# Three pairs of weight sums held in on-chip memory, a block's combinations moved up, constant rows loaded in the merge

**Trace summary.** One profiled execution on the slowest core, in us unless ns is written; L12 is line 12 of the kernel. 1 busy time (PEld: TensorE's weight loads), 2 busy tenths in 40 slices (PEclk: granted clock), 3 DMA queues, 4 the chain that ended last, 5 costly groups with the idle time before them and its releaser, 6 DMA issues. The chain is left out here.

```text
span 1451.3 us, 27942 instructions
## 1 busy us (share of the span) xinstructions
PE 1397.2 (96%) x10628; PEld 1258.7 (87%) x10628; DVE 879.4 (61%) x1426; ACT 629.7 (43%) x1216; POOL 537.1 (37%) x776
## 2 busy tenths in 40 slices
PE   7999989999999999899999999999999998999998
PEld 5999877777777686577889999999999998999998
DVE  6421576666564655565439877666776655454685
ACT  6733645554454554543334433322333223444452
POOL 5213967755655551011101333444333445100052
PEclk9999999999999999999999999999999999999999
DMA  6113557778767664522321445455445547767773
GB/s 191 45 49 90 154 168 220 220 239 242 245 187 223 212 193 146 187 88 74 103 82 59 122 127 157 150 153 152 147 139 153 154 153 231 228 186 244 234 248 115
DMA packets 233103, 236.08 MB, mean 163 GB/s; under 512 B 25395, under 2 KB 164475, under 8 KB 232932
## 3 DMA queue, kind: packets, MB, share of 16 engines
q1 hardware_dynamic: 232970, 234.31, 52.3%
HBM read 184.20 MB, written 50.14 MB: 161 GB/s over the span
## 5 line engine op out<-in xcount | busy, mean ns | idle before, releaser
L636 POOL TENSOR_TENSOR k_page<-k_page,q_bc 128x256 f32<-128x256 f32 x256 | 183.7, 750 | 139.0 <-DMA k_page<-in_cache_fox_k 104.2
L1256 PE MATMUL PS<-ht_hi,w_hi 128*128 128x344 f32 x576 | 194.3, 337 | 3.9 <-POOL w_lo L606 3.7
L1256 PE MATMUL PS<-ht_hi,w_lo 128*128 128x344 f32 x576 | 184.8, 321 | 0.0
L1256 PE MATMUL PS<-ht_lo,w_hi 128*128 128x344 f32 x576 | 184.7, 321 | 0.0
L2714 PE MATMUL PS<-act_hi,wd_hi 128*128 128x258 f32 x616 | 140.8, 287 | 10.0 <-DVE act_lo L2524 7.7
L855 ACT ACTIVATE probs<-probs,stat 128x256 f32<-128x256 f32 (+7 forms) x128 | 98.5, 771 | 97.1 <-DVE stat L1109 96.5
L2714 PE MATMUL PS<-act_hi,wd_lo 128*128 128x258 f32 x616 | 138.8, 284 | 0.0
L2714 PE MATMUL PS<-act_lo,wd_hi 128*128 128x258 f32 x616 | 138.8, 284 | 0.0
L1256 PEld LDWEIGHTS PS<-ht_hi,w_hi 128*128 128x128 f32 x576 | 109.3, 190 | 30.3 <-issue 21.3
L2662 PE MATMUL PS<-ht_hi,wgu_hi 128*128 128x258 f32 x608 | 122.6, 283 | 0.0
L2662 PE MATMUL PS<-ht_lo,wgu_hi 128*128 128x258 f32 x608 | 122.5, 283 | 0.0
(11 more groups left out here) (304 smaller groups left out, 3424.9 us busy)
## 6 DMA issues: line engine op xcount, KB each, us to landing
b_dram<-conv SPq DMA_DIRECT2D x77, 258.0 KB, 3.0
k_page<-in_cache_diff_k SPq DMA_DIRECT2D x64, 256.0 KB, 2.9
k_page<-in_cache_fox_k SPq DMA_DIRECT2D x64, 256.0 KB, 3.3
v_page<-in_cache_diff_v SPq DMA_DIRECT2D x64, 256.0 KB, 3.0
v_page<-in_cache_fox_v SPq DMA_DIRECT2D x64, 256.0 KB, 3.4
act_raw<-b_dram SPq DMA_DIRECT2D x55, 258.0 KB, 3.0
w_raw<-in_w_in SPq DMA_DIRECT2D x24, 512.0 KB, 4.5
wgu_raw<-in_w_gate SPq DMA_DIRECT2D x22, 512.0 KB, 4.5
```

The costliest lines, as they stand in the source:

```text
L636: ins = pool.tensor_tensor(kpage[:, g % 2, c:c + PIECE], kpage[:, g % 2, c:c + PIECE], qbc[:, c:c + PIECE], ALU.mult)
L1256: ins = pe.matmul(PS[:, z_bank(c), 0:THIRD], b[:, k, :], a[:, k, third(i)], start=(k == 0 and p == 0), stop=(k == KC - 1 and p == 2))
```

**Starting point.**

| what | before |
|---|---|
| median of three runs | 1453.96 us |
| the profiled execution's own time | 1453.38 us |
| its span in the trace | 1451.3 us |
| PE (TensorE matmul) busy | 1397.2 us, 96% |
| DVE (VectorE) busy | 879.4 us, 61% |
| ACT (ScalarE) busy | 629.7 us, 43% |
| POOL (GpSimd) busy | 537.1 us, 37% |
| DMA, share of 16 engines | 52.3% |
| granted TensorE clock, mean | 0.993 |

**Computes.**

```python
D_MODEL = 1024; SEQ = 1024; D_FF = 2816     # and 8 sample rows: 1032 tokens
def _conv_ffn(x, prev, pre_g, w_gate, w_up, conv_w, conv_b, w_down, post_g):
    h = _rmsnorm(x, pre_g)
    g = h @ w_gate
    u = h @ w_up
    gp = jnp.concatenate([prev.astype(g.dtype), g], axis=1)
    c = conv_b
    for j in range(CONV_W):
        c = c + conv_w[j] * gp[:, j:j + S]
    a = jax.nn.gelu(c, approximate=True) * u
    out = a @ w_down
    return x + _rmsnorm(out, post_g), gp[:, -(CONV_W - 1):]
```

**Change tried.** Three parts. The rows of constants and the weights of block 1 are loaded by `merge`, behind its last transposes, where `ffn` began with these loads. In the block `PLAIN`, the first with seven products, VectorE calls `combine(f, U2)` ahead of the low part of the token sum and of the weight sums, and the other combinations go between the steps that used to precede them. The weight sums of pairs 8, 9 and 10 are no longer loaded in late chunks, summed, stored and loaded again: whole rows are loaded into `kept`, summed in place by GpSimd, and read there by ScalarE and VectorE in four of the runs.

```diff
 # merge, SyncE
             for n in range(2):
                 sp.wait_ge(x2_stored[n], 16 * ((NS + 1 - n) // 2))
+            sp.wait_ge(t_done, h_batch[NS - 1] + 2)
+            for q in range(2):
+                load_ffn(sp, 1, q)
+            load_constants(sp)
 # ffn
-    LATE_CHUNKS = 4 * NP - 2 * (FC - PLAIN - 1)
+    KEPT = 3
+    STORED = NP - KEPT
+    kept = view(place.at(4 * KC * TOK + 8 * D, "wd_kept", KEPT * 4 * WIDE), q=KEPT, m=4, c=WIDE)
+    is_kept = lambda n: LEFT[n // NP][0] is not None and n % NP >= STORED
+    def left_raw(n):
+        return kept[:, n % NP - STORED, LEFT[n // NP][0], :] if is_kept(n) else w_raw2[n % NW][:, :]
 # ffn, SyncE
+            def load_kept(q, i):
+                if i == 0 and q >= 2:
+                    sp.wait_ge(s_in[q % 2], S_BASE + 64 * STORED + 32 * (q // 2))
+                k = STORED + q
+                sp.dma_start(kept[:, q, 2 * i:2 * i + 2, :].rearrange("p m c -> p (m c)"), io["w_down"][(2 * k + i) * P:(2 * k + i + 1) * P, :]).then_inc(s_in[q % 2], 16)
-            sp.dma_start(rows_in[0:2 * DB, :], ...).then_inc(rows_ready, 16)
...
-            for up in range(2):
-                load_weights(sp, 1, up)
-            sp.wait_ge(evac_done, evacs(FC - 1, GATE2))
+            sp.wait_ge(prod_done, prods(FC - 1, 6))
             for s in range(3, STEPS):
-                for c in late_chunks:
-                    if s == late_load(c) + 2:
-                        store_chunk(c)
-                    if s == late_load(c):
-                        load_chunk(c)
+                if s >= 4 and s % 2 == 0 and s < 4 + 4 * KEPT:
+                    load_kept((s - 4) // 4, (s - 4) // 2 % 2)
                 if s == 9:
                     store_act(FC - 1)
-                if s == 11:
+                if s == 13:
                     store_sums(FC - 1)
-                if s == 13:
+                if s == 15:
                     store_last_sum(FC - 1)
 # ffn, GpSimd
                 if f == FC - 1:
-                    for c in late_chunks[:4]:
-                        left_sums(c)
+                    kept_sums(0)
                 right_sums(f)
-            for c in late_chunks[4:]:
-                left_sums(c)
+            for q in range(1, KEPT):
+                kept_sums(q)
 # ffn, VectorE
                 if f == PLAIN:
+                    combine(f, U2)
                     dve.wait_ge(t_hi_done, 4)
                     dve.tensor_tensor(ht_lo[b12], t1_raw, high(b12), ALU.subtract).then_inc(t_step, 1)
                 if PLAIN <= n < FC:
                     sums(n)
-                if f >= PLAIN:
+                if f > PLAIN:
                     combine(f, U2)
...
+                if f == PLAIN:
+                    combine(f, U3)
                 if f:
                     multiply(f - 1)
+                if f == PLAIN:
+                    combine(f, UP2)
                 if n < FC:
                     low_parts(n, 1)
...
+                if f == PLAIN:
+                    combine(f, UP1)
```

More of the change, by code:

```diff
@@ L1644, in merge, with load_constants @@
     io["row_loads"] = [n + 16 * len(range(s, NS, 2)) * (s < 2) for s, n in enumerate(row_loads)]
+    rows_in, g_rows, io["rows_ready"] = place.at(R_T, "rows_in", FF), place.at(R_T + 4 * 3 * 4 * HALF, "g_rows", P), sem("rows_ready")
+    def load_constants(sp):
+        for at, src in ((slice(0, 2 * DB), io["state_ffn_conv"].rearrange("b j n -> (b j) n")), (slice(2 * DB, 2 * DB + 3), io["conv_w"]),
+                        (slice(2 * DB + 3, 2 * DB + 4), io["conv_b"])):
+            sp.dma_start(rows_in[at, :], src).then_inc(io["rows_ready"], 16)
+        sp.dma_start(g_rows[0:KC, :], io["ffn_post_g"].rearrange("a (d p) -> (a d) p", p=P)).then_inc(io["rows_ready"], 16)
     with nc.Block() as block:
@@ L1916, in ffn @@
     R_LEFT = R_SMALL + 2944 + 2 * (4 * HALF + 16)
-    LATE_CHUNKS = 4 * NP - 2 * (FC - PLAIN - 1)
-    sum_at = [R_SMALL + 2944, R_B + 31072, R_B + 28992, R_B + 31072]
+    KEPT = 3
+    STORED = NP - KEPT
     w_at = lambda n: R_LEFT + 8 * WIDE * n if n < 3 else R_SETS + SET_BYTES + 8 * WIDE * (n - 3)
@@ L1926, in ffn @@
     b_raw = [place.at(b_at(n) + 4 * HALF + 16, "act_raw", HALF) for n in range(NB)]
-    chunk = [view(place.at(at, "wd_sums", 4 * P), m=4, c=P) for at in sum_at]
+    chunk = [view(place.at(at, "wd_sums", 4 * P), m=4, c=P) for at in (R_SMALL + 2944, R_B + 31072)]
+    kept = view(place.at(4 * KC * TOK + 8 * D, "wd_kept", KEPT * 4 * WIDE), q=KEPT, m=4, c=WIDE)
     OS = 4
@@ L1948, in ffn @@
     sum_done = io["logf_in"][0]
[L1949 to L1952, removed]
+    chunks_of = lambda f: range(2 * (f - PLAIN - 1), 2 * (f - PLAIN)) if PLAIN < f <= PLAIN + 2 * STORED else range(0)
     W_BASE, S_BASE, SUM_BASE = 16 * MAPS // 4, 16 * DB * PAGES, 8 * DB * PAGES
     pair_step = sem("pair_step")
-    rows_ready, cst_t, cst_done, zeroed = map(sem, ["rows_ready", "cst_t", "cst_done", "zeroed"])
+    rows_ready = io["rows_ready"]
+    cst_t, cst_done, zeroed = map(sem, ["cst_t", "cst_done", "zeroed"])
     plain_done, plain_evac, prod_done, act_done, evac_done = map(
@@ L2009, in ffn @@
     left_of = lambda s: s if s < 7 * NP else s - 2 * NP
+    is_kept = lambda n: LEFT[n // NP][0] is not None and n % NP >= STORED
+    left_load = lambda n: sum(not is_kept(m) for m in range(n))
     bank_of = lambda r, d: (6, 2, 0, 4)[d] if r < FULL else (2, 3, 0, 1)[d]
@@ L2084, in load_left @@
                 which, i, j = LEFT[p]
-                if n >= 4:
-                    sp.wait_ge(w_in[n % 4], W_BASE + 16 * (n // 4))
+                q = left_load(n)
+                if q >= 4:
+                    sp.wait_ge(w_in[q % 4], W_BASE + 16 * (q // 4))
                 if n < 3:
@@ L2093, in load_left @@
                 if n == NP:
[L2094 to L2098, removed]
+                    for c in range(2):
+                        sp.wait_ge(s_stored[c], S_BASE + 16 * 2 * STORED)
                 src = io["w_down"][(2 * k + i) * P:(2 * k + i + 1) * P, j * WIDE:(j + 1) * WIDE] if which is None else s_dram[which, k]
-                sp.dma_start(w_raw2[n % NW][:, :], src).then_inc(w_in[n % 4], 16)
+                sp.dma_start(w_raw2[n % NW][:, :], src).then_inc(w_in[q % 4], 16)
             def load_right(s):
@@ L2144, in load_chunk @@
                     src = io["w_down"][(2 * k + i) * P:(2 * k + i + 1) * P, :].rearrange("p (j c) -> p j c", j=2)[:, :, q * P:(q + 1) * P]
-                    sp.dma_start(chunk_of(c)[:, 2 * i:2 * i + 2], src).then_inc(s_in[c % 2], 16)
+                    sp.dma_start(chunk[c % 2][:, 2 * i:2 * i + 2], src).then_inc(s_in[c % 2], 16)
             def store_chunk(c):
@@ L2149, in store_chunk @@
                 sp.wait_ge(sum_done, SUM_BASE + 4 * c + 4)
-                sp.dma_start(s_dram[:, k, :, q * P:(q + 1) * P].rearrange("m p c -> p m c"), chunk_of(c)).then_inc(s_stored[c % 2], 16)
+                sp.dma_start(s_dram[:, k, :, q * P:(q + 1) * P].rearrange("m p c -> p m c"), chunk[c % 2]).then_inc(s_stored[c % 2], 16)
+            def load_kept(q, i):
[3 more added lines that the diff above has]
+                sp.dma_start(kept[:, q, 2 * i:2 * i + 2, :].rearrange("p m c -> p (m c)"), io["w_down"][(2 * k + i) * P:(2 * k + i + 1) * P, :]).then_inc(s_in[q % 2], 16)
             def load_x2(t):
@@ L2192, in _ @@
             left = 3
-            sp.wait_ge(evac_done, evacs(FC - 1, GATE2))
+            sp.wait_ge(prod_done, prods(FC - 1, 6))
             for s in range(3, STEPS):
-                for c in late_chunks:
-                    if s == late_load(c) + 2:
-                        store_chunk(c)
-                    if s == late_load(c):
-                        load_chunk(c)
+                if s >= 4 and s % 2 == 0 and s < 4 + 4 * KEPT:
+                    load_kept((s - 4) // 4, (s - 4) // 2 % 2)
                 if s == 9:
                     store_act(FC - 1)
-                if s == 11:
-                    store_sums(FC - 1)
                 if s == NP - 1:
@@ L2206, in _ @@
                 if s == 13:
+                    store_sums(FC - 1)
+                if s == 15:
                     store_last_sum(FC - 1)
@@ L2212, in _ @@
                 while left < 7 * NP and left <= (s if s < 3 * NP else 3 * NP + (s - 3 * NP) * 3 // 2 if s < 5 * NP else 6 * NP + (s - 5 * NP) // 2):
-                    load_left(left)
+                    if not is_kept(left):
+                        load_left(left)
                     left += 1
@@ L2245, in left_sums, with kept_sums, combine_left @@
             def left_sums(c):
-                a11, a21, a12, a22 = (chunk_of(c)[:, m] for m in range(4))
                 n = SUM_BASE + 4 * c
                 pool.wait_ge(s_in[c % 2], S_BASE + 32 * (c // 2 + 1))
+                combine_left(chunk[c % 2], n)
+            def kept_sums(q):
+                pool.wait_ge(s_in[q % 2], S_BASE + 64 * STORED + 32 * (q // 2 + 1))
+                combine_left(kept[:, q], SUM_BASE + 16 * STORED + 4 * q)
```

(18 more changed lines are left out.)

**Predicted.** The prediction took TensorE to bound the MLP. Gains of 2, 3.6 and 6 us made 11.6 us, taken as 10 with some given back to new waits: 1444 us, range 1439 to 1451.

**After the run.** Change in run time: -0.58%.

The changed kernel takes 1446.02 us (median of four runs, 1442.63 to 1446.56), the kernel before beside it 1454.35 us (1453.07 to 1454.81). The ratio is 0.9942, with a 95% interval from 0.9927 to 0.9957: 8.3 us by the medians.

A forecast was written before the change was run, and what follows sets the result against it.

The forecast's parts named there:

- terms of 2, 3.6 and 6 us: Predicted gains at the MLP's start, the first block of seven products and the down product's start, together 11.6 us.
- The loads in the merge: Start of the MLP: earlier loads end TensorE's 1.1 us wait for constants' rows; with half the clock's loss, about 2 us.
- The clock's loss at the constants: Start of the MLP: clock near 0.83 for ten microseconds, about 1.7 us of work lost, half counted as gain.
- The order of the combinations: First block of seven products: U2 first removes a 2.5 us wait and 1.1 us of clock, no other behind: 3.6 us.
- The kept sums: Start of the down product: waits of 7.7 us and clock of 1.75 us, two thirds counted as gain, about 6 us.
- wide sums as the danger: Start of the down product: wide sums delay activations' sums, costing 9 us, ending at 1457 us; slower by over 0.2%: 0.07.

**Why the prediction was right, and where its parts were not.**

**The cause.** The change gave 8.3 us (ratio 0.9942), by two of its three parts. The loads moved into the merge brought VectorE forward, which was what held TensorE at the first block with seven products: from the first matmul of `ffn` to the first of the down product the time fell from 446.7 to 442.6 us, and with these loads alone to 442.7 us, at a time ratio of 0.9980. The kept sums took the down product from 254.4 to 250.9 us, 3.5 us; alone they gave 2.1 us there and a time ratio of 0.9982. Between the four profiles with the full-width sums and the three without, the means differ by 2.8 us there (251.5 against 254.3 us). The new order of the combinations gave nothing by itself: alone its ratio is 1.0002 (0.9987 to 1.0018), and the blocks take 388.1 us in the changed kernel as with the merge's loads alone. The two gains measured alone sum to about 5.5 us of 8.4 by the ratios; their intervals are wide enough to hold the difference, so whether the parts help each other stays open.

**The time.** 1444 us was forecast, 1446 measured, inside the range of 1439 to 1451. That the sum came so close is in part luck: of its terms of 2, 3.6 and 6 us the first was too small, the second had no effect, and the third was too large.

**The loads in the merge: right in direction, mis-sized.** The forecast counted TensorE's wait for the constants (1.1 us) and half of what the clock lost around it, 2 us together. The traces show 4.1 us. The step that failed is that it read only TensorE's waits. In the kernel before, the weights of block 1 stood behind the four constant loads in the same queue and landed at 758.3 us; VectorE waited 2.0 us for them, and from there its work ran nearly without a gap to the combination U2 at 818.6 us, for which TensorE waited. The chain of waits showed this: it entered VectorE from that load and left it at U2. Earlier loads moved VectorE by 3.1 us and TensorE's place with it: the wait for U2 ended 66.1 us after the first matmul of `ffn`, in place of 69.2 us. The clock's loss at the constants, half of which the forecast counted, was worth nothing: with the kept sums alone, where these loads are as before, the clock stayed full there, and TensorE only waited 1.7 us more for VectorE, and its wait for U2 ended at 69.3 us. The rest of the gain, about 1 us, is the clock behind U2 (0.89 before, 1.00 with the loads in the merge); as it also fell to 0.89 behind an equally long wait with the kept sums alone, this may be chance and not the loads' doing.

**The order of the combinations: wrong.** The step was that with U2 first its wait goes "and no other wait stands behind it", 3.6 us. The wait in block 3, the first with seven products, did go, and one of 2.44 us came in block 4. With the order alone on the kernel before, 2.5 us became 3.2 us one block later. TensorE, no longer stopped, ran into the next place where VectorE was late, hidden before because TensorE came later. Moving U2 ahead in block 4 too only sent the wait on to the combination U3 (2.72 us, blocks 387.6 us against 388.1). The source was the queue: block 5's weights were issued at 828.0 us behind a store that waited for GpSimd, some 4.7 us after their buffer was free. With that one load ahead of the store, TensorE had no wait in the blocks at all, they took 384.7 us, and the time ratio was 0.9920.

**The kept sums: right in direction, too large in size.** 6 us were forecast, two thirds of the 9.4 us of waits and clock; 3.5 us came. The queue's 13.9 us of waiting for GpSimd's chunks did go; whether their stores, the loads that came back or the clock gave the gain, no run separates. The clock, 0.95 there before, was 1.00 in the changed kernel, but 0.90 and 0.95 in two others with the same sums. What took back a good part is the sums themselves: four times as wide, they meet VectorE's low parts, which then take 1.77 us in place of 0.68, and VectorE's busy time from 1210 to 1245 us rose from 18.96 to 26.74 us. With the sums cut to 8 of 512 columns it was 19.89 us, TensorE's waits for low parts in this stretch fell from 6.3 to 1.0 us and the down product from 250.9 to 244.6 us. So the wide sums cost about 6 us of what the change could have given. The whole fell by less, to a ratio of 0.9914, about 4 us below the changed kernel; in the profile of that run the clock cost 2.3 us in the blocks. The forecast named wide sums as the danger, but by another way, the activations' sums and stores being held up; the queue did wait 4.8 us at one such store, for VectorE's product, and 1.9 us with the narrow sums, but all seven waits of TensorE ended with a slowed low part.

**What to carry to other kernels.**

A wait that is taken away is worth what lies between it and the next late arrival of the same producer, so follow that producer back, here from VectorE to a load that stood behind a store in an in-order queue, before counting the wait as gain. Read the chain of waits from its beginning and not only the waits of the busy engine: a load some 60 us earlier set when VectorE came to its combination. When work is moved to GpSimd in wide operations, add what it does to VectorE's operations beside it, as these may be the ones that TensorE waits for.

**What the runs showed of the hardware.**

The clock does not answer equal waits equally. With the merge's loads alone and with the kept sums alone, TensorE waited 2.56 us at the same place, for U2 in block 3. The clock stayed full behind the first and fell behind the second. The window from 815 to 830 us in these two kernels, in this order:

```profile
815.00:830.00 15.00, 12.35 (x100) 12.15 (x101) 9.49 (x12) 3.88 (x4) 1.38 (x1) 1.00 0.35 98
```

```profile
815.00:830.00 15.00, 12.44 (x91) 12.23 (x90) 10.13 (x12) 3.87 (x4) 1.55 (x1) 0.89 0.25 73
```

The same is seen in block 4. With the kept sums narrow, TensorE waited 2.70 us there and the clock fell behind it; in the changed kernel it waited 2.44 us at the same place and with U2 first in that block too 2.72 us, and it did not fall. The window from 830 to 850 us, first with narrow sums, then the changed kernel:

```profile
830.00:850.00 20.00, 17.30 (x121) 17.10 (x120) 13.43 (x16) 5.04 (x5) 8.79 (x9) 0.83 0.40 121
```

```profile
830.00:850.00 20.00, 17.56 (x144) 17.21 (x143) 14.17 (x17) 5.05 (x5) 8.52 (x8) 1.00 0.44 132
```

A mean of 0.83 over 20 us is the lower of the clock's two levels, 1.2 GHz in place of 2.4, for a third of the window: 121 matmuls started in place of 144. The blocks took 390.4 us there against 388.1, and the edit between these two kernels acts only behind the blocks. So a difference of 1 to 2 us between two profiles can be the clock's alone.
